# Meta queries of four heads in one attention unit, and blocks and halves laid anew over the steps

## The diff under test

The first attention gets 18 units in place of 24. The 16 meta queries of the four differential heads form one unit (`META_A`), those of the four grouped pairs another (`META_B`): each head's queries take 32 rows of the unit, of which the first 16 are meta queries and the rest are not used. Their turned probabilities go into small tensors of their own (`meta_a`, `meta_b`), and their product with the values is a product of its own for each head, so that the product of the other 256 queries is 256 columns wide and no longer 272. The bias of the meta unit is loaded by four more small transfers. The tables that lay blocks, halves, rotations, turns of the values, norms and splits over the steps are written anew: twelve blocks on steps 0 to 11 (before: 0 to 15, with gaps), eight halves on steps 13 to 21 (before: 16 to 25).

```diff
--- before.py
+++ after.py
@@ -244,24 +244,27 @@
     TILE_NAME = {"ret_qk": "ret_in", "ret_g": "ret_in", "mk": "kv", "mq": "wq"}
 
 
-    UNITS0 = [(j, t) for j in (4, 5, 6, 7, 0, 1, 2, 3) for t in range(3)]
+    META_B, META_A = 8, -1
+    UNITS0 = ([(j, t) for j in (4, 5, 6, 7) for t in range(2)] + [(META_B, 2)] + [(j, t) for j in (0, 1) for t in range(2)]
+              + [(META_A, 2)] + [(j, t) for j in (2, 3) for t in range(2)])
     N0 = len(UNITS0)
     FIRST0 = [("kb", 0), ("vb", 0), ("qb", 0), ("qb", 1), ("qb", 2), ("qb", 3)]
-    BLOCK0 = {4 * j + x + (4 * j + x == 14): (name, j) for j in range(4) for x, name in enumerate(("qa", "ka", "va"))}
-    TURN_V0 = {4: 0, 8: 1, 12: 2, 22: 3}
-    ROT0 = {1: 1, 3: 2, 7: 3}
-    HALF0 = {n + (16 if n < 6 else 17 if n == 6 else 18): n for n in range(8)}
-    SUBLN0 = {25: (0, 1), 26: (2,), 28: (3,)}
+    BLOCK0 = {3 * j + x: (name, j) for j in range(4) for x, name in enumerate(("qa", "ka", "va"))}
+    TURN_V0 = {4: 0, 7: 1, 10: 2, 13: 3}
+    ROT0 = {1: 1, 3: 2, 5: 3}
+    HALF0 = {n + (13 if n < 7 else 14): n for n in range(8)}
+    SQUARE0 = {17: (0, 1), 19: (2,), 21: (3,)}
+    SUBLN0 = {19: (0, 1), 20: (2,), 22: (3,)}
     SUBLN_BANK0 = {0: 0, 1: 1, 2: 2, 3: 5}
-    HIGH0 = {27: (0, 1), 28: (2,)}
-    SPLIT0 = 15
+    HIGH0 = {21: (0, 1), 22: (2,)}
+    SPLIT0 = 12
     EARLY0 = {n: b for n, b in enumerate((3, 4, 0, 1, 2))}
     COLUMN0 = {"qa": (0, 0), "ka": (1, 0), "va": (2, 0), "qb": (3, 0), "kb": (4, 0), "vb": (4, 1)}
 
     def pv0(s):
 
         u = s - 3
-        return UNITS0[u][0] if 0 <= u < N0 and u % 3 == 2 else None
+        return UNITS0[u][0] if 0 <= u < N0 and UNITS0[u][1] else None
 
     def plan_first_stage():
 
@@ -736,6 +739,9 @@
     relrow = ropet[0:A_HEADS + C_HEADS, :, :].rearrange("p a b -> p (a b)")
     spare = cst[:, CONST["decay"][0]:CONST["decay"][0] + 8 * T0].rearrange("p (a b) -> p a b", a=8)
     vT, head_rms, sub_sq, sub_rms = spare[:, 0:2, :], spare[:, 2:7, :], spare[:, 0:4, :], spare[:, 4:8, :]
+    meta_a = area(3 * 4 * META, 3, 4 * META)
+    meta_b = ropet.rearrange("p a b -> p (a b)")[:, 0:3 * 2 * 4 * META].rearrange("p (k m q) -> p k m q", k=3, m=2)
+    bias_meta = spare[:, 7, :]
     onehot = pT[0:BUCKETS, 0, 0, :, :].rearrange("p a b -> p (a b)")
     onehot_table = pT[0:BUCKETS, 0, 1, 0, 0:A_HEADS + C_HEADS]
 
@@ -1288,6 +1294,9 @@
 
         src = bass.AP(A["scratch"].tensor, 0, [[1, P], [NREL, A_HEADS], [1, TW]])
         pool.dma_start(bias_a, src).then_inc(bias_a_loaded, 16)
+        for h in range(A_HEADS):
+            pool.dma_start(bias_meta[32 * h:32 * h + 32, :],
+                           bass.AP(A["scratch"].tensor, h * NREL, [[1, 32], [1, T0]])).then_inc(bias_a_loaded, 16)
 
         def meta_bias():
 
@@ -1480,7 +1489,7 @@
                 mm.then_inc(sum_full, 1)
 
         KT = [(0, P), (P, 2 * P), (2 * P, T0)]
-        QT = [(META, META + P), (META + P, T0), (0, META)]
+        QT = [(META, META + P), (META + P, T0), (0, P)]
 
         pe.wait_ge(const_loaded, 16)
         take(("norm", 0))
@@ -1512,8 +1521,29 @@
             pe.wait_ge(qk_normed, n + 2)
             pe.matmul(o[:, 0:T0], const("rotq"), qb[:, n, :], start=True, stop=True).then_inc(psum_full, 1)
 
+        def meta_scores(s):
+
+            j = UNITS0[s][0]
+            if j == META_B:
+                pe.wait_ge(rope_done, 3 + 3)
+                of = [(qb[:, h, :], kd[:, h // 2, :]) for h in range(4)]
+            else:
+                for h in range(4):
+                    got(("qa", h))
+                    got(("ka", h))
+                of = [(qka[:, h, :], qka[:, 4 + h, :]) for h in range(4)]
+            take(("score0", s))
+            for h, (q, k) in enumerate(of):
+                for m in range(2):
+                    mm = pe.matmul(psum[32 * h:32 * h + 32, 2 * (s % 2) + m, 0:T0], q[64 * m:64 * m + 64, 0:32],
+                                   k[64 * m:64 * m + 64, 0:T0], start=True, stop=True)
+            mm.then_inc(psum_full, 1)
+
         def scores0(s):
             j, t = UNITS0[s]
+            if t == 2:
+                meta_scores(s)
+                return
             a, b = QT[t]
             if j >= 4:
                 q, k = qb[:, j - 4, :], kd[:, (j - 4) // 2, :]
@@ -1539,19 +1569,43 @@
                                       const("ident")[0:b - a, 0:b - a])
             mm.then_inc(psum_full, 1)
 
+        def meta_values(j):
+
+            o = take(("pv0", j))
+            for h in range(4):
+                got(("vturn", h if j == META_A else 4))
+            got(("turn0", UNITS0.index((j, 2))))
+            if j == META_A:
+                for h in range(4):
+                    for kt, (ka, kb) in enumerate(KT):
+                        mm = pe.matmul(o[:, META * h:META * h + META], va[0:kb - ka, kt, P * h:P * h + P],
+                                       meta_a[0:kb - ka, kt, META * h:META * h + META], start=(kt == 0), stop=(kt == 2))
+            else:
+                for g in range(2):
+                    for kt, (ka, kb) in enumerate(KT):
+                        for m in range(2):
+                            mm = pe.matmul(o[64 * m:64 * m + 64, 2 * META * g:2 * META * g + 2 * META],
+                                           vb[0:kb - ka, kt, 64 * g:64 * g + 64],
+                                           meta_b[0:kb - ka, kt, m, 2 * META * g:2 * META * g + 2 * META],
+                                           start=(kt == 0), stop=(kt == 2))
+            mm.then_inc(psum_full, 1)
+
         def values0(j):
+            if j in (META_A, META_B):
+                meta_values(j)
+                return
             o = take(("pv0", j))
             got(("vturn", min(j, 4)))
             got(("turn0", max(u for u, (i, _) in enumerate(UNITS0) if i == j)))
             for kt, (ka, kb) in enumerate(KT):
                 for m in range(1 if j < 4 else 2):
                     if j < 4:
-                        mm = pe.matmul(o[:, 0:T0], va[0:kb - ka, kt, P * j:P * j + P], pT[0:kb - ka, j % 2, kt, 0, :],
-                                       start=(kt == 0), stop=(kt == 2))
+                        mm = pe.matmul(o[:, 0:REAL], va[0:kb - ka, kt, P * j:P * j + P],
+                                       pT[0:kb - ka, j % 2, kt, 0, META:T0], start=(kt == 0), stop=(kt == 2))
                     else:
                         g = 64 * ((j - 4) // 2)
-                        mm = pe.matmul(o[64 * m:64 * m + 64, 0:T0], vb[0:kb - ka, kt, g:g + 64],
-                                       pT[0:kb - ka, j % 2, kt, m, :], start=(kt == 0), stop=(kt == 2))
+                        mm = pe.matmul(o[64 * m:64 * m + 64, 0:REAL], vb[0:kb - ka, kt, g:g + 64],
+                                       pT[0:kb - ka, j % 2, kt, m, META:T0], start=(kt == 0), stop=(kt == 2))
             mm.then_inc(psum_full, 1)
 
         def subln(h):
@@ -2345,8 +2399,26 @@
                 act.wait_ge(exp_done, s + 1)
                 act.sem_inc(act_drained, 1)
 
+        def meta_turned(s):
+
+            j = UNITS0[s][0]
+            o = full(("turn0", s))
+            o = o if j >= 4 else o.unsqueeze(1)
+            for m in range(2 if j == META_B else 1):
+                dst = meta_b[:, 0:2, m, :] if j == META_B else meta_a[:, 0:2, :]
+                act.activation(dst.rearrange("p k (h i) -> p k h i", h=4),
+                               o[:, m, 0:2 * P].rearrange("p (k h i) -> p k h i", k=2, h=4)[:, :, :, 0:META], ACT.Copy)
+            for m in range(2 if j == META_B else 1):
+                dst = meta_b[0:META, 2, m, :] if j == META_B else meta_a[0:META, 2, :]
+                ins = act.activation(dst.rearrange("p (h i) -> p h i", h=4),
+                                     o[0:META, m, 2 * P:3 * P].rearrange("p (h i) -> p h i", h=4)[:, :, 0:META], ACT.Copy)
+            ins.then_inc(act_drained, 1)
+
         def turned0(s):
             j, t = UNITS0[s]
+            if t == 2:
+                meta_turned(s)
+                return
             a, b = QT[t]
             o = full(("turn0", s))
             o = o if j >= 4 else o.unsqueeze(1)
@@ -2360,7 +2432,7 @@
         def square_output(h):
             if h == 0:
                 act.wait_ge(qk_normed, 5)
-            act.wait_ge(act_drained, uses["pv0", h]["drained"])
+            act.wait_ge(act_drained, max(uses["pv0", h]["drained"], uses["pv0", META_A]["drained"]))
             act.activation(sub_sq[:, (h + 2) % 4, :], xn[:, h, :], ACT.Square).then_inc(subsq_ready, 1)
 
         for s in range(N0 + 5):
@@ -2378,9 +2450,9 @@
             if s == SPLIT0:
                 act.wait_ge(psum_full, uses["va", 3]["full"])
                 split_input("att0", 4, xn[:, 4:8, :], xh[:, 4:8, :],
-                            lambda c: (act_drained, uses["pv0", 4 + c]["drained"]))
-            if pv0(s - 1) is not None and pv0(s - 1) < 4:
-                square_output(pv0(s - 1))
+                            lambda c: (act_drained, uses["pv0", META_B]["drained"]))
```

(13 more changed lines are left out.)

## The program it belongs to

```python
N_META, SEQ, Q_BLOCK, HEAD_DIM = 16, 256, 128, 64          # 272 tokens; D_MODEL = 1024

def _sweep(fn, q):
    S = q.shape[1] - N_META
    meta_out = fn(q[:, :N_META], jnp.int32(0))              # 16 meta queries, then blocks of 128 queries
    ...
    return jnp.concatenate([meta_out, out], axis=1)

def _diff_attention(q, k, v, lam, table, pos):              # 4 heads, each a pair of softmaxes
    def block(qb, start):
        bias = _rel_bias(table, qpos, pos, 0, A_HEADS)
        s = jnp.einsum('bqhcd,bshcd->bhcqs', qb, k).astype(jnp.float32) * scale + bias[None, :, None]
        p = jax.nn.softmax(s, axis=-1)
        attn = p[:, :, 0] - lam * p[:, :, 1]
        return jnp.einsum('bhqs,bshv->bqhv', attn.astype(v.dtype), v)
    return _sweep(block, q)

def _gqa_dense(q, k, v):                                    # 8 query heads on 2 key heads
    def block(qb, start):
        s = jnp.einsum('bqkgd,bskd->bkgqs', qb, k).astype(jnp.float32) * scale
        p = jax.nn.softmax(s, axis=-1)
        return jnp.einsum('bkgqs,bskd->bqkgd', p.astype(v.dtype), v)
    return _sweep(block, q)

def _even_mixer(...):
    qa, ka, va, qb, kb, vb = jnp.split(h @ w_in, EVEN_SPLITS, axis=-1)
    ...
    oa = _rmsnorm(_diff_attention(qa, ka, va, lam, table, pos), subln) * (1.0 - lam_init)
    qb, kb = rms norm and axial rope of each
    ob = _gqa_dense(qb, kb, vb)
    return jnp.concatenate([oa.reshape(B, L, -1), ob.reshape(B, L, -1)], axis=-1) @ w_out
```

## Where the time went without the edit

| | |
|---|---|
| time, median of 3 runs (lowest to highest) | 1395.19 us (1394.59 to 1396.07) |
| the profiled execution, its own time | 1397.13 us |
| its span in the profile | 1395.3 us |
| mean granted TensorE clock | 0.991 |
| PE busy (share of the span) | 1343.5 us (96%) |
| DVE busy | 812.9 us (58%) |
| ACT busy | 570.4 us (41%) |
| POOL busy | 157.8 us (11%) |

### One profiled run, no edit

How to read it: one execution, slowest core, us unless ns; L and a number is a source line. 1 busy time by engine, 2 the same in 40 slices (tenths; PEclk the granted TensorE clock), 3 DMA queues, 4 the chain that set the end, 5 groups by cost and what they waited for, 6 DMA issues and landing times.

```text
span 1395.3 us, 25152 instructions
## 1 busy us (share of the span) xinstructions
PE 1343.5 (96%) x9890; PEld 1054.1 (76%) x9890; DVE 812.9 (58%) x1475; ACT 570.4 (41%) x1007; POOL 157.8 (11%) x154
## 2 busy tenths in 40 slices
PE   7899899999999999999999999997999999998897
PEld 7677899999868999999989996443448678454343
DVE  7878877677876857578767856111117766311112
ACT  4557544444675544446344733111115353111111
POOL 2000064332100532311000010000000001000000
PEclk9999999999999999999999999999999999999998
DMA  9141554444414444454543679999998349999995
GB/s 365 71 182 61 191 210 182 181 157 174 163 51 163 182 182 182 180 193 170 186 177 121 254 316 362 414 425 426 414 414 361 120 205 414 404 422 428 422 412 224
DMA packets 47049, 354.38 MB, mean 254 GB/s; under 512 B 5078, under 2 KB 10582, under 8 KB 26208
## 3 DMA queue, kind: packets, MB, share of 16 engines
q1 hardware_dynamic: 45008, 347.77, 62.7%
q0 software_dynamic: 928, 4.30, 0.8%
q10 hardware_dynamic: 1008, 0.85, 0.2%
HBM read 351.81 MB, written 1.09 MB: 253 GB/s over the span
## 4 chain that ended last, share of the span: by engine, by line
PE 82%; DMA 9%; DVE 5%; ACT 2%; issue 1%; SPq 1%; POOL 1%; DVEq 0%; ACTq 0%; POOLq 0%
PE psum L1972 17%; PE psum L1394 14%; PE psum L1396 14%; PE psum L1395 14%; DMA ring<-w_expert_dram 7%; PE psum L1951 3%; PE psum L1429 2%; DMA ring<-w_dense_dram 2%; PE psum L1464 2%; PE psum L1934 1%; PE psum L1808 1%; PE psum L1807 1%; PE psum L1809 1%; DVE weight_low L2732 1%; PE psum L1527 1%
## 5 line engine op out<-in xcount | busy, mean ns | idle before, releaser
L1394 PE MATMUL psum<-x_high,weight_low 128*128 128x256 f32 (+1 forms) x1096 | 317.4, 290 | 4.0 <-DVE arena L2797 1.9
L1395 PE MATMUL psum<-x_low,weight_high 128*128 128x256 f32 (+1 forms) x1096 | 311.2, 284 | 0.0
L1396 PE MATMUL psum<-x_high,weight_high 128*128 128x256 f32 (+1 forms) x1096 | 310.6, 283 | 0.0
L2732 DVE TENSOR_TENSOR weight_low<-ring,weight_high 128x1024 fp32r<-128x1024 f32 x196 | 247.1, 1274 | 80.7 <-ACT weight_high L2229 80.1
L2229 ACT ACTIVATE weight_high<-ring 128x1024 fp32r<-128x1024 f32 x196 | 204.8, 1055 | 130.1 <-PE psum L1396 99.4
L1394 PEld LDWEIGHTS psum<-x_high,weight_low 128*128 128x128 f32 x1096 | 205.8, 188 | 14.9 <-issue 7.5
L1396 PEld LDWEIGHTS psum<-x_high,weight_high 128*128 128x128 f32 x1096 | 206.7, 189 | 0.0
L1395 PEld LDWEIGHTS psum<-x_low,weight_high 128*128 128x128 f32 x1096 | 206.2, 188 | 0.5
L1972 PE MATMUL psum<-ring,xn 128*32 128x512 f32 (+2 forms) x800 | 144.1, 612 | 5.4 <-DMA ring<-w_expert_dram 5.4
L1394 PE MATMUL psum<-hidden_high,weight_low 128*128 128x272 f32 (+1 forms) x512 | 145.9, 285 | 0.2 <-DVE hidden_low L2936 0.2
L1396 PE MATMUL psum<-hidden_high,weight_high 128*128 128x272 f32 (+1 forms) x512 | 146.0, 285 | 0.0
(11 more groups left out here) (422 smaller groups left out, 2455.3 us busy)
## 6 DMA issues: line engine op xcount, KB each, us to landing
ring<-w_dense_dram SPq DMA_DIRECT2D x66, 2048.0 KB, 7.9
ring<-w_expert_dram SPq DMA_DIRECT2D x30, 2048.0 KB, 20.9
ring<-w_expert_dram SPq DMA_DIRECT2D x34, 1024.0 KB, 12.2
ring<-w_expert_dram SPq DMA_DIRECT2D x60, 512.0 KB, 13.0
arena<-w_expert_dram SPq DMA_DIRECT2D x22, 512.0 KB, 18.7
constants_sb<-w_expert_dram SPq DMA_DIRECT2D x5, 2048.0 KB, 15.2
ahead_a<-w_expert_dram SPq DMA_DIRECT2D x4, 2048.0 KB, 17.9
arena<-w_expert_dram SPq DMA_DIRECT2D x4, 2048.0 KB, 14.7
```

Of the source, the lines that this page charges most:

```text
L1394: pe.matmul(o, wl[:, c % 4, cols], high, start=start, stop=False)
L1395: pe.matmul(o, wh[:, c % 4, cols], low, start=False, stop=False)
L1396: return pe.matmul(o, wh[:, c % 4, cols], high, start=False, stop=stop)
L2732: v.tensor_tensor(split_view(wl, (name, j), c), quarter_view((name, j), q), split_view(wh, (name, j), c).bitcast(F32), ALU.subtract).then_ ...
```

## Forecast, written ahead of the run

The prediction took TensorE to bound the kernel where the change acts. Minus 2.5 us inside the steps and minus 1.5 us in the tail gave minus 4 us, 1391.2 us, with a range of 1386.5 to 1395.5 us.

## Measured

Run time stayed within half a per cent, up by 0.48%.

The changed kernel takes 1401.66 us (median of 5, 1400.39 to 1405.18) beside 1395.77 us for the kernel before on the same chip: a ratio of 1.0048, 95% interval 1.0034 to 1.0063. It is slower by nearly 6 us, where 4 us less were predicted. The page of the changed kernel (its profiled execution took 1400.39 us) says little by itself: the busy sums of TensorE, VectorE and ScalarE stay or fall a little, and the missing time is in none of them.

A forecast was written before the change was run, and what follows sets the result against it.

The forecast's parts named there:

- the last half product: In the tail: placed between the last values and the last norm, it fills TensorE's idle time, minus 1.5 us.
- Transpositions: On TensorE: the eight meta units' transpositions become nine records, so about 3 us go.
- Meta scores: On TensorE: they cost 5.1 us; products on two halves of the output rows run side by side, 2 us off.
- Values over 256 columns: On TensorE: value products over 256 columns in place of 272 save about 1 us.
- Short value products: Added on TensorE: 48 short records for the meta values, 6 us, or 4.5 us with half of them side by side.
- fewer turns between kinds of work: On TensorE: six fewer such turns save about 1 us, an estimate.
- The named way to the other side: Steps 0 to 5: blocks and rotations overload VectorE, short value products stay undiminished, time 1397 us; slower at 0.11.
- the work inside the steps: TensorE's removed and added work within the stage's steps, ahead of the tail: sum minus 2.5 us.

## Afterwards

### Why the prediction was wrong

The prediction was 4 us less, 1391.2 us in a range of 1386.5 to 1395.5; the kernel took 1401.66 us beside 1395.77, slower by 0.48% (interval 0.34 to 0.63%).

**The main cause: the last half product was put where it had to wait for VectorE.** The prediction saw that TensorE idled twice for about 1.1 us in the stage's tail, and reckoned that the last half product, laid between the last values and the last norm's sum, would fill that time and bring 1.5 us. This step failed. It looked at TensorE's idle time and at the position of the work, and not at what the work needs. The half product shares its bank with the one before it, and with the new tables that one is added to the residual on VectorE behind two heads' norms (2.65 us each) and a weight split (1.22 us). TensorE stood still for 4.28 us, its clock fell to half for what came next (12 matmuls in 2.9 us in place of 1.6), and the sum for the last norm came at 147.23 us in place of 141.17, with the filler matmuls (3.67 us) behind it in issue order and no idle time left to hide them. The output projection's second half began at 151.45 us in place of 146.50, 4.95 us later than before. With one edit, VectorE adding the half product ahead of the norms, the wait was gone, the half product did fill the idle time, and the kernel took 1397.06 us beside 1396.72: 1.0001 (0.9989 to 1.0014) in place of 1.0048. That edit takes back the loss, as far as the intervals tell. It brings no gain by itself.

**The wait first, the clock second.** With nine filler matmuls in the wait TensorE kept its full clock, and the kernel still took 1402.37 us beside 1396.72: 1.0037 (1.0024 to 1.0049). From the start of the last values to the output projection's second half the tail took 8.21 us before, 13.11 us with the change and 11.34 us with the filler. So of the 4.9 us that the tail grew by, the half clock, itself a consequence of the wait, made 1.8 us, and the wait 3.1 us. The Trainium skill, in "TensorE: Matmul & The Clock Gate" (What's actually happening), says that the gate sets the clock by how busy the array has been of late. The trace agrees in the tail: after 140 to 144 us with 0.06 us of work, the next 4 us were granted 0.50.

**The sum of TensorE's work came out near, but one term was mis-sized and one was missing.** Transpositions: 3 us less predicted, 2.8 us measured (20.4 us to 17.6). Meta scores, the mis-sized term: 2 us less predicted, because products on two halves of the output rows run side by side, and 3.7 us measured (5.1 to 1.4), since all eight products of a unit, on their own rows and columns of the array, run side by side: 16 records start to end in 0.69 us. The Trainium skill says in the same page (Part 3: Packing small matmuls) that matmuls at different tile positions run concurrently, and the trace agrees. Values over 256 columns: 1 us predicted, 0.7 us measured. Short value products: 4.5 us more predicted, 5.4 us measured by groups, 4.7 us (3.44 + 1.25) by the timeline, where nothing is counted twice. Together 1.8 us less by groups, against 1.5 us predicted without the estimate for fewer turns between kinds of work, which no row isolates. It came near in part by luck: the scores gave 1.7 us more than predicted, and the other three terms 1.4 us less. Missing was that the 24 short records in a row (3.44 us) let TensorE's clock fall to half for about 3.4 us right behind them (granted 0.57 to 0.69 in one stretch of 4 us, 0.89 to 1.00 in the one beside it). With three quarters of the records left out the clock didn't fall, and it didn't fall either when all were kept but the records of the four heads had long matmuls between them; the stage was then 1.5 us shorter (98.38 us against 99.88). The clock's fall thus takes back most of what the units saved.

**A second place of the layout was not seen.** The new tables leave the step at which the grouped heads' outputs are split without a projection block, and TensorE waited 1.37 us for the split. A wait of 1.19 us for ScalarE soon after is new too, but has another cause, which stays open: it stayed at 1.10 us when the block was put back. With the twelfth block back on that step, on top of the edit to VectorE's order, the first wait was gone and the stage 1.7 us shorter (99.88 us against 101.56); the time went from 1.0001 to 0.9993 of the kernel before, two values whose intervals overlap.

**The named way to the other side was the wrong one.** It said that VectorE would be overloaded in steps 0 to 5, and took its load, 17.5 us of 20, from the stretch from 120 to 140 us. At the start of the stage, from 40 to 60 us, VectorE was busier, with 19.18 us before and 19.21 us with the change, and still it did not hold TensorE up more than before. There TensorE was no slower than before (18.04 us busy of 20 from 40 to 60 us, where it had 17.78, and 20.00 of 20 from 60 to 80 us), and the short products, which it wanted undiminished at 6 us, cost 5.4 us by groups and are in the sum above. The loss came from the tail.

**What was right, once the order was mended.** With the three edits (residual ahead of the norms, block back on its step, short products spread) the stage is 3.75 us shorter than before (98.38 against 102.13 us), near the 4 us of the prediction, with the last half product in the former idle time. Up to the start of the last values 3.14 us are gone, of which 1.6 us are that half product, which moved behind them; from there on 0.61 us are gone in spite of it. By this estimate the work inside the steps gave 1.5 us where 2.5 were predicted, and the idle time of the tail 2.2 us where 1.5 were predicted, so that the two misses nearly cancel. The time was 1394.53 us beside 1396.90, a ratio of 0.9984 (0.9972 to 0.9996): about 2 us, with 0.6 to 3.9 inside the interval.

Left open: the 1.8 us that the full clock gave in the tail with the filler are read from one profiled execution, and the times (1.0037 against 1.0048, with intervals that overlap) don't resolve them.

### What to carry to other kernels

When work is moved into an engine's idle time, follow each thing that it needs (its bank's last reader above all) to the engine that frees it, in that engine's new order: here the idle time in the tail was itself in part a wait for that same engine, and work put there can be tied to the end of the chain that it should have hidden. When steps are removed, what stood between two dependent pieces goes with them, so every pair that the steps kept apart must be looked at anew. Price rows of short matmuls with the clock behind them, and spread them between long ones.

### What the hardware showed that was not expected

- TensorE's granted clock fell without any idle time in the records: behind 24 float32 records of 16 columns in 3.44 us, in each of the five kernels that issued them in one row (0.60 granted from 128 to 132 us in the changed kernel, 0.60 from 124 to 128 us in the one with the addition ahead of the norms and the block back on its step). With 6 such records, or with all 24 in four groups of six and long matmuls between the groups, it stayed at 1.00. That is one profiled execution of each of the seven kernels.
- The clock can also fall in one execution and not in another, with the same instructions. At about 42 us, where all eight kernels have run the same instructions on TensorE, it fell to half in three of the eight profiled executions and stayed full in five. From 36 to 40 us TensorE was busy for 1.83, 1.75 and 1.27 us where it fell, and for 1.66, 1.69, 2.04, 2.01 and 1.63 us where it did not, so the busy time just ahead doesn't separate them. Between two score records just there (40.51 and 44.37 us in the changed kernel) lay 3.86 us where it stayed full and 5.39, 5.38 and 6.54 us where it fell.
- Eight products of 64 rows on 32 columns of the array each (16 records of 272 columns) took 0.69 us together, where a single pair of 64 rows on 128 columns (4 records) takes 0.73 us.
